# Adding expert results to the residual by accumulating transfers, and taking two tiles' norm statistics on ScalarE

**Profiler page.** How to read it: one execution, slowest core, us unless ns; L and a number is a source line. 1 busy time by engine, 2 the same in 40 slices (tenths; PEclk the granted TensorE clock), 3 DMA queues, 4 the chain that set the end, 5 groups by cost and what they waited for, 6 DMA issues and landing times.

```text
span 858.1 us, 10046 instructions
## 1 busy us (share of the span) xinstructions
PE 841.4 (98%) x4030; PEld 686.1 (80%) x4030; DVE 574.7 (67%) x729; ACT 428.0 (50%) x431; POOL 147.8 (17%) x132
## 2 busy tenths in 40 slices
PE   9999999999999999999999999999999999999995
PEld 7888888888888678888876988888888678888863
DVE  4532434356765789999987536326666699999978
ACT  4433232343622378888876121122214288888861
POOL 2400000011400113324313300000000223322212
PEclk9999999999999999999999999999999999999998
DMA  9993313112359299999969632320257599999862
GB/s 343 363 356 99 97 52 98 50 50 69 108 216 372 107 366 358 370 343 353 334 224 393 236 102 95 100 96 1 99 215 276 206 377 347 382 350 345 292 261 113
DMA packets 80548, 193.36 MB, mean 225 GB/s; under 512 B 8084, under 2 KB 8272, under 8 KB 80369
## 3 DMA queue, kind: packets, MB, share of 16 engines
q1 hardware_dynamic: 67344, 159.46, 51.6%
q0 software_dynamic: 13152, 33.19, 10.6%
HBM read 178.95 MB, written 29.38 MB: 243 GB/s over the span
## 4 chain that ended last, share of the span: by engine, by line
PE 90%; DVE 7%; ACT 2%; issue 0%; POOL 0%; POOLq 0%; ACTq 0%; DVEq 0%
PE ps L511 61%; PE ps L917 9%; PE ps L858 3%; PE ps L684 2%; PE ps L570 2%; PE ps L669 2%; PE ps L886 1%; DVE xt_lo L1882 1%; DVE w_lo L1444 1%; PE ps L590 1%; PE ps L595 1%; DVE arena L1484 1%; PE ps L901 1%; PE ps L773 1%; PE ps L766 1%; PE ps L528 1%
## 5 line engine op out<-in xcount | busy, mean ns | idle before, releaser
L1444 DVE TENSOR_TENSOR w_lo<-arena,w_hi 128x2048 fp32r<-128x2048 f32 x99 | 227.2, 2297 | 120.6 <-ACT w_hi L1120 119.0
L1120 ACT ACTIVATE w_hi<-arena 128x2048 fp32r<-128x2048 f32 x100 | 191.6, 1916 | 157.0 <-PE ps L511 149.8
L511 PE MATMUL ps<-w_hi,xt_hi 128*128 128x512 f32 x480 | 192.5, 401 | 0.0
L511 PE MATMUL ps<-w_hi,xt_lo 128*128 128x512 f32 x480 | 187.5, 391 | 0.0
L511 PE MATMUL ps<-w_lo,xt_hi 128*128 128x512 f32 x480 | 187.2, 390 | 0.0
L511 PE MATMUL ps<-xt_hi,w_hi 128*128 128x512 f32 (+1 forms) x304 | 116.6, 383 | 0.0
L511 PE MATMUL ps<-xt_hi,w_lo 128*128 128x512 f32 (+1 forms) x304 | 115.1, 379 | 0.0
L511 PE MATMUL ps<-xt_lo,w_hi 128*128 128x512 f32 (+1 forms) x304 | 115.0, 378 | 0.0
L511 PEld LDWEIGHTS ps<-w_hi,xt_lo 128*128 128x128 f32 x480 | 90.1, 188 | 19.1
L511 PEld LDWEIGHTS ps<-w_lo,xt_hi 128*128 128x128 f32 x480 | 90.3, 188 | 17.7
L511 PEld LDWEIGHTS ps<-w_hi,xt_hi 128*128 128x128 f32 x480 | 90.2, 188 | 17.4
(11 more groups left out here) (255 smaller groups left out, 1115.9 us busy)
## 6 DMA issues: line engine op xcount, KB each, us to landing
arena<-in_moe_w_gu SPq DMA_DIRECT2D x64, 1024.0 KB, 15.5
arena<-in_moe_w_down SPq DMA_DIRECT2D x32, 1024.0 KB, 16.5
arena<-in_mlstm_w_in SPq DMA_DIRECT2D x16, 1024.0 KB, 6.8
arena<-in_conv_w_in SPq DMA_DIRECT2D x12, 1024.0 KB, 11.0
expert_out<-ln_b POOLq DMA_DIRECT2D x8, 1024.0 KB, 13.5
arena<-expert_out SPq DMA_DIRECT2D x16, 512.0 KB, 7.4
arena<-in_mlstm_w_out SPq DMA_DIRECT2D x4, 1024.0 KB, 5.1
x_of_experts<-arena SPq DMA_DIRECT2D x8, 512.0 KB, 10.1
```

The costliest lines, as they stand in the source:

```text
L511: ins = pe.matmul(out, a, b, start=first and n == 0, stop=last and n == 2)
L1120: act.activation(w_hi[:, parity, :], raw(slot), ACT.Copy).then_inc(s_hi, 1)
L1444: dve.tensor_tensor(w_lo[:, parity, :], raw(slot), w_hi[:, parity, :].bitcast(F32), ALU.subtract).then_inc(s_lo, 1)
```

**Timings so far.**

| | before |
|---|---|
| three timed runs, us | 857.63, 860.22, 862.64 (median 860.22) |
| profiled execution: its own time, its span, us | 860.29, 858.1 |
| TensorE matmul, busy us (share of the span) | 841.4 (98%) |
| VectorE, busy us (share) | 574.7 (67%) |
| ScalarE, busy us (share) | 428.0 (50%) |
| GpSimd, busy us (share) | 147.8 (17%) |
| chain that ended last, by engine | PE 90%, DVE 7%, ACT 2% |
| granted TensorE clock, mean, as a share of full speed | 0.993 |
| load of one result row block (512 KB), median from issue to landing, us | 7.4 |

**Computes.**

```python
for i in range(DEPTH):                                   # 2 layers
    mix = _mlstm_mixer(x, ...) if i % 2 == 0 else _shortconv_mixer(x, ...)
    x = _layer_norm(ALPHA * x + mix, ln1_g[i], ln1_b[i])
    ffn = _grouped_moe(x, router_w, router_b, moe_w_gu[i], moe_w_down[i])   # combine[:, e] * expert_e(x), top 2 of 16
    x = _layer_norm(ALPHA * x + ffn, ln2_g[i], ln2_b[i])
```

**Patch.** For tiles 2 and 3, ScalarE scales the residual in its place in SBUF, and GpSimd issues two accumulating transfers per tile that add the two result rows onto it, the second of a tile after the first has landed. SyncE loads results of tiles 0 and 1 alone. GpSimd adds tile 1's two rows behind these issues. ScalarE copies tiles 2 and 3 unscaled into the banks once their transfers have landed; TensorE adds no loaded results for them. ScalarE takes these tiles' sum and sum of squared deviations by two passes with an accumulating output, in place of VectorE's `bn_stats` and `bn_aggr`. One `spin` (a product whose result is not used) ahead of the first tile's sum goes in each layer. Hunks of the `late` blocks and of semaphore counts alone are left out.

```diff
@@ -465,12 +470,9 @@
                     sp.wait_ge(s_sca[b], scattered[b] * (layer + 1))
-                for t in range(NT):
-                    if t == 1:
-                        sp.wait_ge(s_lo, SPLIT0[layer] + 2 * E)
-                    if t == NT - 1:
-                        sp.wait_ge(s_dlo, E * (layer + 1))
-                    results_load(layer, t, s_yb[t])
+                results_load(layer, 0, s_yb[0])
+                sp.wait_ge(s_lo, SPLIT0[layer] + 2 * E)
+                results_load(layer, 1, s_yb[1])
 
...
@@ -616,8 +618,9 @@
                     place_rows(t, half, near_hot, (near_hi, near_lo), False)
-                    pe.wait_ge(s_yt, (NT - 1) * layer + t)
-                    add_results(t, half)
+                    if t == 1:
+                        pe.wait_ge(s_yt, layer + 1)
+                        add_results(t, half)
                     place_rows(t, half, last_hot, (last_hi, last_lo), True).then_inc(s_ysum, 1)
...
@@ -1062,7 +1065,6 @@
 
-            spin(1, 4)
             first_tile_sum(0)
...
@@ -1129,8 +1130,22 @@
             def root(call, t):
-                act.wait_ge(s_stat, NT * call + t + 1)
+                act.wait_ge(s_stat, NT * call + 2 * (call // 2) + t + 1)
                 act.activation(std[:, t:t + 1], mean_var[:, t, 1:2], ACT.Sqrt, bias=eps_ln[:, :]).then_inc(s_std, 1)
+
+            def tile_stats(call, t):
+                layer, n = call // 2, NT * call + 2 * (call // 2) + 2 * t - 2
+                total = ps[:, 2 * t:2 * t + 2, :]
+                unread = raw(8 + t).rearrange("p (a b n) -> p a b n", a=2, b=2)
+                act.wait_ge(s_ysum, 2 * NT * layer + 2 * t + 2)
+                act.activation(unread[:, 0], total, ACT.Identity, scale=-1.0 / D, accum_out=mean_var[:, t, 0:1]
+                               ).then_inc(s_stat, 1)
+                act.wait_ge(s_stat, n + 1)
+                act.activation(unread[:, 1], total, ACT.Square, bias=mean_var[:, t, 0:1], accum_out=mean_var[:, t, 1:2]
+                               ).then_inc(s_stat, 1)
+                act.wait_ge(s_stat, n + 2)
+                act.activation(std[:, t:t + 1], mean_var[:, t, 1:2], ACT.Sqrt, scale=1.0 / D, bias=eps_ln[:, :]
+                               ).then_inc(s_std, 1)
 
...
@@ -1252,7 +1267,10 @@
                 return act.activation(ps[:, 2 * t:2 * t + 2, :], x_back[:, t, :].rearrange("p (b n) -> p b n", b=2),
-                                      ACT.Copy, scale=ALPHA)
+                                      ACT.Copy, scale=ALPHA if t < 2 else 1.0)
+
+            def residual_scaled(t):
+                return act.activation(x_back[:, t, :], x_back[:, t, :], ACT.Copy, scale=ALPHA)
 
...
@@ -1263,6 +1281,7 @@
                 for t in range(2, NT):
+                    act.wait_ge(s_yb[t], 32 * (layer + 1))
                     residual_in_bank(t).then_inc(s_ax, 1)
...
@@ -1331,6 +1350,8 @@
                         near_result_hi()
+                        act.wait_ge(s_xb, 16 * (layer + 1))
+                        residual_scaled(2).then_inc(s_xs, 1)
                     if left > 1:
...
@@ -1354,6 +1375,7 @@
                 n = act.value_load(most[0:1, 0:1], min_val=0, max_val=T)
+                residual_scaled(3).then_inc(s_xs, 1)
                 step(E - 1, 3, 3, 1)
...
@@ -1389,8 +1415,8 @@
             unit_hi(SPLIT_CONV + 1, 1, raw_count(2, 1), 1)
-            root(1, 2)
-            root(1, 3)
+            tile_stats(1, 2)
+            tile_stats(1, 3)
             halves_hi(3, (2, 3))
...
@@ -1425,8 +1451,9 @@
             last_residuals(1)
-            for t in range(1, NT):
-                root(3, t)
+            root(3, 1)
+            for t in range(2, NT):
+                tile_stats(3, t)
 
...
@@ -1475,10 +1502,10 @@
                         dve.wait_ge(s_lnp, 16 + 32 * (call + 1))
-                    dve.wait_ge(s_stat, NT * call + t + 1)
+                    dve.wait_ge(s_stat, NT * call + 2 * layer + (t + 1 if t < 2 else 2 * t))
                     step_done(dve.scalar_tensor_tensor(out=halves(z[:, t, :]), in0=total(t),
                                                        scalar=mean_var[:, t, 0:1], in1=halves(ln_g[:, :]),
-                                                       op0=ALU.subtract, op1=ALU.mult))
+                                                       op0=ALU.subtract if t < 2 else ALU.add, op1=ALU.mult))
                     dve.wait_ge(s_std, NT * call + t + 1)
...
@@ -1494,7 +1521,6 @@
                 for t in range(2, NT):
-                    stat(t)
                     scale_and_shift(t)
...
@@ -2170,9 +2196,20 @@
 
-                for t in range(1, NT):
-                    pool.wait_ge(s_yb[t], 32 * (layer + 1))
-                    add_results(t).then_inc(s_yt, 1)
+                def results_onto_residual(k, t):
+                    row = k * T + t * P
+                    return pool.dma_start(x_back[:, t, :], target[row:row + P, :], accum_op=ALU.add)
+
+                for b in range(2):
+                    pool.wait_ge(s_sca[b], scattered[b] * (layer + 1))
+                for t in range(2, NT):
+                    pool.wait_ge(s_xs, 2 * layer + t - 1)
+                    results_onto_residual(0, t).then_inc(s_yb[t], 16)
+                for t in range(2, NT):
+                    pool.wait_ge(s_yb[t], 32 * layer + 16)
+                    results_onto_residual(1, t).then_inc(s_yb[t], 16)
+                pool.wait_ge(s_yb[1], 32 * (layer + 1))
+                add_results(1).then_inc(s_yt, 1)
 
```

More of the change, by code:

```diff
@@ L284, in trunk @@
         s_y0 = sem("first_tile_results_added")
+        s_xs = sem("residual_scaled")
         s_yt = sem("tile_results_added")
@@ L437, in late_loads @@
                     sp.wait_ge(s_y0, layer + 1)
-                    sp.wait_ge(s_yt, (NT - 1) * (layer + 1))
+                    sp.wait_ge(s_yt, layer + 1)
                     for r in range(1, ROUNDS):
@@ L450, in late_loads @@
                     sp.wait_ge(L["sca"], 16 * E * (ROUNDS - 1))
-                    for t in range(NT):
+                    for t in range(2):
                         results_load(layer, t, L["y"])
+                    for t in range(2, NT):
+                        sp.wait_ge(s_yb[t], 32 * (layer + 1))
+                    sp.dma_start(x_back[:, 2:NT, :], x_dram[layer][2 * P:T, :].rearrange("(t p) d -> p t d", p=P)
+                                 ).then_inc(L["y"], 16)
             def residual_back(layer):
@@ L1011, in late_experts @@
                     pe.wait_ge(L["xt"], E * (ROUNDS - 1) + 2)
-                    pe.wait_ge(L["ys"], NT)
+                    pe.wait_ge(L["ys"], 3)
             router(0)
@@ L1381, in late_experts @@
                         residual_in_bank(t).then_inc(L["xt"], 1)
+                    act.wait_ge(L["y"], 16 * 5)
+                    for t in range(2, NT):
+                        residual_scaled(t).then_inc(L["xt"], 1)
+                    act.wait_ge(L["ys"], 3)
             late_experts(0, experts(0))
@@ L1722, in centred @@
                         dve.wait_ge(s_lnp, 16 + 32 * (call + 1))
-                    dve.wait_ge(s_stat, NT * call + t + 1)
+                    dve.wait_ge(s_stat, NT * call + 2 * (call // 2) + t + 1)
                     step_done(dve.scalar_tensor_tensor(out=zn[:, t, :], in0=z[:, t, :], scalar=mean_var[:, t, 0:1],
@@ L1984, in late_experts @@
                             dve.wait_ge(L["sca"], n * 16)
-                    dve.wait_ge(L["y"], 32 * NT)
+                    dve.wait_ge(L["y"], 16 * 5)
                     add_results().then_inc(L["ys"], 1)
@@ L2200, in experts @@
                             pool.wait_ge(L["sca"], n * 16)
-                    pool.wait_ge(L["y"], 32 * NT)
-                    for t in range(1, NT):
-                        add_results(t).then_inc(L["ys"], 1)
+                    pool.wait_ge(L["y"], 16 * 5)
+                    add_results(1).then_inc(L["ys"], 1)
+                    pool.wait_ge(L["xt"], E * (ROUNDS - 1) + 4)
+                    n = E * (ROUNDS - 1)
+                    for t in range(2, NT):
+                        for k in range(2):
+                            n += 1
+                            results_onto_residual(k, t).then_inc(L["sca"], 16)
+                            pool.wait_ge(L["sca"], n * 16)
+                    pool.engine_nop().then_inc(L["ys"], 1)
             def conv_remainder(half):
```

**After the run.** Change in run time: +1.6%.

| | before | after |
|---|---|---|
| median of the timed runs, us | 859.67 (4 runs) | 873.77 (4 runs: 872.76 to 876.57) |
| ratio, 95% interval | | 1.0164 [1.0137, 1.0191] |
| profiled execution: its own time, its span, us | 860.29, 858.1 | 876.57, 874.4 |
| TensorE matmul busy, us (share) | 841.4 (98%) | 841.1 (96%) |
| VectorE, ScalarE, GpSimd busy, us | 574.7, 428.0, 147.8 | 567.5, 441.3, 145.1 |

The change makes the kernel 14.1 us slower. To see where, the two profiled executions are cut at marks that both have. Their spans differ by 16.3 us and the medians by 14.1: the profiled execution of the changed kernel was the slowest of its four.

A forecast was written before the change was run, and what follows sets the result against it. Layer 0's seam was taken as bound by TensorE, layer 1's by VectorE's norms of four tiles to the end. Gains of 2.8 + 4 - 0.8 = 6 us gave 854.2 us, range 848.5 to 863.

The forecast's parts named there:

- the pace of plain loads: Both seams: at this pace tile 3 is complete just when needed; a further 0.8 us taken off for a slower one.
- 2.8 us gained, as forecast: Layer 0's seam: 4.3 us taken off TensorE, 1.5 us back as waits for ScalarE and VectorE, 2.8 us gained.
- The four adds and the spin: Layer 0's seam: four half-tile adds of 0.86 us in all and a 0.86 us spin leave TensorE, counted as 4.3 us.
- 4 us gained, as forecast: Layer 1's seam: spin, statistics and tile 0's last step gain, tile 1's later add costs; net about 4 us.
- Tile 1's add was put 2 to 3 us later: Layer 1's seam: it stands behind both first accumulating transfers, begins 2 to 3 us later; about 2 us reaches VectorE.
- The statistics were put at 3.0 us: Layer 1's seam: two tiles lose VectorE statistics with handovers, about 1.5 us each, 3.0 us in all.
- Tile 0's last step: Layer 1's seam: 3.41 us against 1.28 beside GpSimd's adds; two of three adds go, worth up to 2.1 us.
- The other side: Both seams: slow accumulating transfers stall each some 4 us beyond the gains, about 868 us; slower by over 0.5%, chance 0.17.

**Why the prediction was wrong.**

**The outcome.** The kernel became 14.1 us slower, 1.64%, where 854.2 us, 6 us faster, had been forecast. The main cause is the accumulating transfers: with them writing instead of adding, and nothing else changed, the kernel took 865.35 us instead of 873.77, so that 8.4 us hang on the addition inside the transfer. What they hold up first is GpSimd's add of tile 1's rows, which stands behind their issues in GpSimd's queue: it began 9.1 us later in layer 0's seam and 7.5 us later at the end. While they ran, the DMA engines were as busy as before (1.05 and 1.06) but moved 303 to 316 GB/s instead of 366 to 391; with writing they moved 399 GB/s at a share of 1.04.

**The step that failed** is the sentence that the bytes stay the same and that, at the pace of plain loads, tile 3 is complete just when it is needed, with 0.8 us off for a slower pace. The bytes did stay the same (193.36 and 193.34 MB); the pace did not. Measured, tile 3's two chained transfers took 22.6 us in layer 0's seam and 20.4 us at the end. Written instead of added, they took 16.5 and 12.9 us; the kernel before had all four tiles' rows, by plain loads that don't wait for one another, 13.7 us behind the first issue in layer 0's seam (448.52 to 462.25 us). The pace was assumed. The profile of the kernel before had a hint, a median of 7.4 us for one plain load: two of these in a row are 14.8 us, more than the 13.7 us that the rows of all four tiles had taken, and that was at the pace of plain loads.

**Layer 0's seam: 2.8 us gained, as forecast; 9.1 us lost, as measured.** The four adds and the spin did leave TensorE, but TensorE no longer set the pace. It waited 7.09 us for tile 1's add, which GpSimd could begin only behind the first pair's landings and the second pair's issues, 22.0 us behind the last scatter where it had been 12.9. From the start of this add to the convolution products both kernels took 29.3 us: what TensorE was spared there came back in full. A good part of it came back through the clock. During the wait the granted clock fell to its lower level, and for some 4 us products started every 0.43 us instead of every 0.23 us, close to 2 us lost. The forecast had no term for the clock. Of the 9.1 us, 1.7 us stand ahead of the loads: the last scatter took that much longer until SyncE could issue them, and this time went up and down between 4.2 and 7.5 us over the kernels of this study, with no order that I can name.

**The last seam: 4 us gained, as forecast; 4.2 us lost.** Tile 1's add came 7.5 us later, and from there to the end the changed kernel took 20.9 us instead of 24.2, so that 3.4 us were won back. Four terms:

- Tile 1's add was put 2 to 3 us later, with 2 us of it reaching VectorE. It began 7.5 us later, counted from the last scatter.
- The clock had no term here either. TensorE waited 6.97 us for that add, the granted clock was 0.50 from 855 to 860 us, and the first eight products and adds behind the wait took 5.2 us on the chain, against some 2.7 us at the full clock (0.86 us for a pair of adds, 0.93 us for four products): 2.5 us lost.
- The statistics were put at 3.0 us. In the changed kernel they were worth 2.1 us of profile behind tile 1's add, so this term nearly held. On the kernel before they were worth 0.6 to 0.8 us: there TensorE still adds the loaded rows of tiles 2 and 3, and with VectorE relieved its tile sums set the length. A gain on a chain ends where the next chain begins. With the statistics alone on the kernel before the time was 860.98 us, no change.
- Tile 0's last step, 3.41 us instead of 1.28, was put down to GpSimd's adds. This holds. It took 1.28 us in the changed kernel, where no add of GpSimd ran beside it, and steps of this kind took 1.94 to 3.40 us in seven other kernels where one was running when the step began. In an eighth, the kernel before with ScalarE's statistics, the step took 1.28 us and GpSimd's two adds beside it 5.79 us instead of 4.86. The Trainium skill, SBUF — State Buffer, "SBUF: two separate sides", says that VectorE with two SBUF inputs and a GpSimd operation that reads SBUF need one pair of ports, and that whichever starts first holds it for the whole instruction. The trace agrees: VectorE's 3.41 us ended 1.1 us after GpSimd's adds had (842.63 and 841.54 us). The 2.1 us were won, but only on a part of the seam that waited for tile 1 anyway.

**The other side** was named with its mechanism, slow accumulating transfers that hold up tile 1's add and ScalarE's next root, and with 868 us; it got 0.17. Mechanism right, size too small by 6 us: the landing of an accumulating transfer took 10.2 and 9.6 us in the median (7.1 and 5.5 us for SyncE's plain loads beside them). With a disputed operation that no row priced, and both seams depending on it, that side should have had more, and the range should have reached over it.

**What is shown and what isn't.** Shown: the addition in the transfer (8.4 us), and that the statistics and the spins are no part of the loss (875.07 us with the transfers alone, VectorE's statistics and the spins kept). The size of the addition's share is less sure: 8.4 us by the medians, some 10 by the ratios, 7.2 in the seams of the two profiled executions. Changing order alone, with tile 1's add and root first, gave 871.65 us, and taking the second transfer of each tile away gave 870.10 us; each is 2 to 4 us, and they don't add up with the addition's share, since each cure uncovers the wait behind it. Tile 1's own plain load then took 10.6 to 12.2 us on the chain of the last seam beside GpSimd's transfers, whether these added or wrote. The new order also made a wait of its own: in the last seam of all three kernels with tile 1's root first, ScalarE's copy of tile 2 stood behind that root, and TensorE waited 2.3 us for it. With one transfer per tile its rows had landed some 4 us before; in the other two kernels, about 1 us before. Moving GpSimd's add alone, without the root, was not tried. Writing with tile 1 first, where I had expected 855 to 858 us, took 867.00 us. With writing alone, the loss that is left stands in layer 0's seam, where TensorE still waited 3.64 us for tile 1's add. What part of it belongs to the queue, the shared engines or the chain of two stays open.

**What to carry to other kernels.**

A transfer that adds is not a transfer that copies: here it took 2.9 to 3.4 us longer from issue to landing (1.2 to 1.8 us with tile 1's add issued first) and kept the DMA engines busy for fewer bytes. Count the dependent transfers between the moment when the data are there and the moment when they are needed, each at its full landing time, and look at what stands behind them in the issuing engine's queue; work that has nothing to do with them, as tile 1's add here, must not stand there. A wait of TensorE can cost more than its length: behind waits of 7 us it lost another 2 to 2.5 us at the lower clock. When a chain is shortened, read off the timeline how soon the next engine's chain takes over; that, and not the time removed, is the gain.

**What the runs showed of the hardware.**

- One accumulating transfer of 512 KB took 9.6 to 10.2 us from issue to landing in the median in the changed kernel, a writing one from the same queue 6.2 to 7.3 us. Over the five kernels that add, the medians of a seam were 8.1 to 11.6 us, over the two that write 6.2 to 8.2 us. GpSimd spent 0.84 to 0.98 us on issuing the first kind and 0.53 to 0.58 us on the second.
- The Trainium skill, DMA: Bandwidth & Descriptors, "SDMA does more than copy", says that additions run in small compute units inline with the data stream. It names no cost for them; the runs show one, as 303 to 316 GB/s at full DMA share instead of 366 to 391.
- During a wait of 7.09 us the granted clock fell from 1.00 (466 to 468 us) to 0.50 (470 to 475 us), and behind it TensorE's products ran at that lower level for some 4 us, 0.43 us from one to the next instead of 0.23.
- VectorE's step with two operands in SBUF took up to 3.41 us instead of 1.28 beside GpSimd's add, and GpSimd's two adds, 4.86 us in the kernel before, up to 5.79 us. Where VectorE was also given the scaling and adding of tile 2's rows, to save TensorE 1.72 us, two such steps in a row took 5.4 us instead of 2.6, TensorE waited 4.63 us and then ran ten products in 4.15 us instead of 2.33 at the lower clock. That kernel took 863.70 us, 859.46 without this step.
